# Moving two sets of elementwise adds from GpSimd to VectorE, keeping the last weight blocks, and storing the last tiles from SyncE

### What is the reference?

```python
h   = rmsnorm(x, g_pre_mix)
q, k, v, u = split(h @ w_in)                  # q, k rotated (rope)
attn = sliding_window_attention(q, k, v)      # window 128, sinks
pooled = pool_mix(u)                          # trailing means over 2/4/8/16 positions
mix = concat(rmsnorm(attn), rmsnorm(pooled)) @ w_out
x = x + rmsnorm(mix, g_post_mix)
hf = rmsnorm(x, g_pre_mlp)
ff = square(relu(hf @ w_up)) @ w_down         # 1024 -> 4096 -> 1024
x = x + rmsnorm(ff, g_post_mlp)
gate = sigmoid(x @ w_ple_gate + b_ple_gate)
x = x + gate * (pe @ w_ple)
```

### What does the change do?

The first group's adds of the mix to x move from GpSimd to VectorE, each right behind its multiply. The last group's gate blocks are not fetched again: the blocks of group 4 are used for group 5 as well. The last group's adds of the gated term move to VectorE, and its stores are issued by SyncE. The table PLAN is new throughout; most entries move by a few units of some thousands, and in the first group the squares `m4` now stand among the evictions `ue` of group 1, where they stood behind them.

```diff
+X_DVE = (0,)
...
-    ("oe", 0, 0): (1708.67, 0.35), ("m3", 0, 0): (1742.37, 2.3), ("m4", 0, 0): (1772.98, 1.3),
+    ("oe", 0, 0): (1710.47, 0.35), ("m3", 0, 0): (1744.1, 2.3), ("m4", 0, 0): (1764.37, 0.12),
-    ("qr", 1, 0): (1713.18, 0.12), ("u", 1, 0): (2029.67, 0.73), ("ue", 1, 0): (1764.29, 0.28),
+    ("qr", 1, 0): (1714.48, 0.12), ("u", 1, 0): (2023.79, 0.78), ("ue", 1, 0): (1764.77, 0.24),
...
     blocks = [(k, g, b // 4) for k, g, b in ORDER
-              if k in ("out", "up", "down", "gate") and b % 4 == 0]
+              if k in ("out", "up", "down", "gate") and b % 4 == 0 and (k, g) != ("gate", NG - 1)]
+    assert blocks[-2:] == [("gate", NG - 2, 0), ("gate", NG - 2, 1)]
...
                 elif kind == "gate":
-                    buf = ring_wait(("gate", g, i // 4))
+                    buf = ring_wait(("gate", min(g, NG - 2), i // 4))
...
                 elif kind == "m4":
-                    e.wait_ge(s_x2.sem, s_x2.at[g, i])
+                    e.wait_ge(x2_of(g).sem, x2_of(g).at[g, i])
...
                     e.scalar_tensor_tensor(out=v, in0=v, scalar=gcol[:, 24 + i:25 + i], in1=ps[:, 7, 0:M], op0=ALU.mult,
                                            op1=ALU.mult).then_inc(s_mx.sem, 1)
+                    if g in X_DVE:
+                        e.wait_ge(s_mx.sem, s_mx.at[g, i])
+                        x = x_all(g)[:, i, :]
+                        e.tensor_tensor(out=x, in0=x, in1=v8(mixb, M)[:, i, :], op=ALU.add).then_inc(s_x2v.sem, 1)
...
                     e.scalar_tensor_tensor(out=t, in0=t, scalar=1.0, in1=ps[:, mlp_bank(("ple", g, i)), 0:M], op0=ALU.add,
                                            op1=ALU.mult).then_inc(s_mul.sem, 1)
+                    if g == NG - 1:
+                        e.wait_ge(s_mul.sem, s_mul.at[g, i])
+                        e.wait_ge(s_x3b.sem, s_x3b.at[g, i])
+                        v = v8(ff_of(g), M)[:, i, :]
+                        e.tensor_tensor(out=v, in0=v, in1=t, op=ALU.add).then_inc(s_yl.sem, 1)
...
-                elif kind == "m3":
+                elif kind == "m3" and g not in X_DVE:
...
-                elif kind == "tn":
+                elif kind == "tn" and g < NG - 1:
...
+                elif (kind, g) == ("tn", NG - 1) and i % 2:
+                    M = NC[g]
+                    e.wait_ge(s_yl.sem, s_yl.at[g, i])
+                    e.dma_start(out=y[:, XOFF[g] + (i - 1) * M:XOFF[g] + (i + 1) * M],
+                                in_=ff_of(g)[:, (i - 1) * M:(i + 1) * M]).then_inc(d_yl.sem, 16)
```

More of the change, by code:

```diff
@@ L73 @@
 PLAN = {
-    ("tab", 0, 0): (141.7, 0.0), ("xm", 0, 0): (292.72, 0.0), ("xr", 0, 0): (-85.58, 0.0), ("v", 0, 0): (727.27, 0.0),
-    ("ve", 0, 0): (148.11, 0.0), ("k", 0, 0): (624.09, 0.0), ("kr", 0, 0): (198.29, 0.0), ("cmP", 0, 0): (835.32, 0.0),
-    ("cpr", 0, 0): (179.69, 0.0), ("cmA", 0, 0): (1366.95, 0.0), ("car", 0, 0): (1689.17, 0.0),
[3 rows of a table removed]
-    ("ue", 0, 0): (102.15, 2.51), ("pool", 0, 0): (211.61, 1.01), ("pmm", 0, 0): (769.07, 0.11),
[4 rows of a table removed]
-    ("xb", 0, 0): (3664.72, 5.38), ("gate", 0, 0): (3682.65, 0.23), ("gate", 0, 1): (3690.44, 0.03),
[5 rows of a table removed]
@@ L91 @@
[L91 to L100, removed]
[3 rows of a table removed]
-    ("pool", 1, 0): (1854.26, 0.03), ("pmm", 1, 0): (2200.55, 0.97), ("pe", 1, 0): (2013.87, 1.51),
[4 rows of a table removed]
-    ("gate", 1, 0): (4957.58, 0.33), ("gate", 1, 1): (4965.2, 3.43), ("tn", 1, 0): (4668.76, 0.62),
[5 rows of a table removed]
@@ L115 @@
[L115 to L119, removed]
[3 rows of a table removed]
-    ("pool", 2, 0): (2815.99, 4.83), ("pmm", 2, 0): (3153.85, 0.24), ("pe", 2, 0): (2944.12, 2.57),
[4 rows of a table removed]
@@ L128 @@
-    ("gate", 2, 0): (5665.22, 0.78), ("gate", 2, 1): (5735.72, 1.55), ("tn", 2, 0): (5731.73, 0.73),
[5 rows of a table removed]
[L134 to L138, removed]
[3 rows of a table removed]
@@ L142 @@
-    ("pool", 3, 0): (4171.38, 1.13), ("pmm", 3, 0): (4302.57, 6.03), ("pe", 3, 0): (4298.75, 2.43),
[4 rows of a table removed]
-    ("gate", 3, 0): (7481.43, 3.6), ("gate", 3, 1): (7583.1, 0.08), ("tn", 3, 0): (6856.09, 1.39),
[5 rows of a table removed]
-    ("down", 3, 1): (6403.16, 7.24), ("down", 3, 2): (6487.04, 5.89), ("down", 3, 3): (6694.79, 0.82),
-    ("tab", 4, 0): (4935.04, 0.0), ("xm", 4, 0): (5084.67, 0.0), ("xr", 4, 0): (5080.46, 0.0),
-    ("v", 4, 0): (5186.45, 0.0), ("ve", 4, 0): (5197.9, 0.0), ("k", 4, 0): (5157.32, 0.0),
-    ("kr", 4, 0): (5192.14, 0.0), ("cmP", 4, 0): (5284.6, 0.0), ("cpr", 4, 0): (5256.82, 0.0),
@@ L157 @@
-    ("cmA", 4, 0): (5343.14, 0.0), ("car", 4, 0): (5484.47, 0.0), ("m2", 4, 0): (5754.1, 0.0),
[3 rows of a table removed]
-    ("pool", 4, 0): (5205.74, 1.07), ("pmm", 4, 0): (5267.26, 3.4), ("pe", 4, 0): (5215.46, 5.52),
[4 rows of a table removed]
-    ("gate", 4, 0): (8584.49, 1.02), ("gate", 4, 1): (8907.29, 0.42), ("tn", 4, 0): (8400.06, 3.41),
[5 rows of a table removed]
-    ("down", 4, 1): (7891.98, 1.41), ("down", 4, 2): (7909.12, 0.15), ("down", 4, 3): (7931.83, 0.56),
-    ("tab", 5, 0): (6114.53, 0.0), ("xm", 5, 0): (5929.21, 0.0), ("xr", 5, 0): (6045.27, 0.0),
-    ("v", 5, 0): (6370.42, 0.0), ("ve", 5, 0): (6438.23, 0.0), ("k", 5, 0): (6035.34, 0.0),
@@ L175 @@
-    ("kr", 5, 0): (6194.65, 0.0), ("cmP", 5, 0): (6579.82, 0.0), ("cpr", 5, 0): (6536.65, 0.0),
-    ("cmA", 5, 0): (6761.12, 0.0), ("car", 5, 0): (6668.26, 0.0), ("m2", 5, 0): (7645.47, 0.0),
[3 rows of a table removed]
-    ("pool", 5, 0): (6329.83, 1.27), ("pmm", 5, 0): (6484.36, 3.35), ("pe", 5, 0): (6452.82, 0.11),
[4 rows of a table removed]
-    ("gate", 5, 0): (9143.81, 3.8), ("gate", 5, 1): (9287.78, 0.0), ("tn", 5, 0): (9016.34, 0.15),
[5 rows of a table removed]
-    ("down", 5, 1): (8202.48, 0.02), ("down", 5, 2): (8231.25, 0.4), ("down", 5, 3): (8310.37, 1.08),
+    ("tab", 0, 0): (141.37, 0.0), ("xm", 0, 0): (281.28, 0.0), ("xr", 0, 0): (-85.34, 0.0), ("v", 0, 0): (727.16, 0.0),
@@ new lines @@
+    ("ve", 0, 0): (146.96, 0.0), ("k", 0, 0): (648.77, 0.0), ("kr", 0, 0): (207.77, 0.0), ("cmP", 0, 0): (841.07, 0.0),
+    ("cpr", 0, 0): (179.36, 0.0), ("cmA", 0, 0): (1368.84, 0.0), ("car", 0, 0): (1690.92, 0.0),
[3 rows of a table added]
+    ("ue", 0, 0): (101.83, 2.51), ("pool", 0, 0): (211.29, 1.01), ("pmm", 0, 0): (766.93, 0.11),
[4 rows of a table added]
+    ("xb", 0, 0): (3665.6, 5.38), ("gate", 0, 0): (3683.19, 0.23), ("gate", 0, 1): (3691.29, 0.04),
[5 rows of a table added]
+    ("down", 0, 0): (3212.16, 15.63), ("down", 0, 1): (3446.22, 4.67), ("down", 0, 2): (3496.6, 0.02),
@@ new lines @@
+    ("down", 0, 3): (3497.47, 0.05), ("hs", 0, 0): (-168.53, 0.0), ("hm", 0, 0): (477.38, 0.0),
+    ("hx", 0, 0): (-52.83, 0.0), ("hh", 0, 0): (92.89, 0.0), ("hkr", 0, 0): (186.95, 0.0),
+    ("esk", 0, 0): (616.18, 0.0), ("pwp", 0, 0): (234.97, 0.0), ("wpl", 0, 0): (2171.69, 0.0),
+    ("wpp", 0, 0): (3691.85, 0.0), ("so", 0, 0): (2130.84, 0.0), ("old", 0, 0): (8348.9, 0.0),
+    ("tbs", 0, 0): (91.84, 0.0), ("tbc", 0, 0): (94.77, 0.0), ("cm", 0, 0): (1727.95, 0.65),
+    ("tab", 1, 0): (1669.86, 0.0), ("xm", 1, 0): (964.45, 0.0), ("xr", 1, 0): (1425.83, 0.0),
@@ new lines @@
+    ("v", 1, 0): (2039.18, 0.0), ("ve", 1, 0): (1942.47, 0.0), ("k", 1, 0): (1875.84, 0.0),
+    ("kr", 1, 0): (1784.23, 0.0), ("cmP", 1, 0): (2223.92, 0.0), ("cpr", 1, 0): (2067.09, 0.0),
+    ("cmA", 1, 0): (2245.2, 0.0), ("car", 1, 0): (2133.86, 0.0), ("m2", 1, 0): (2703.36, 0.0),
[3 rows of a table added]
+    ("pool", 1, 0): (1854.75, 0.03), ("pmm", 1, 0): (2201.04, 0.97), ("pe", 1, 0): (2014.64, 1.51),
[4 rows of a table added]
+    ("gate", 1, 0): (4961.85, 0.38), ("gate", 1, 1): (4969.39, 3.38), ("tn", 1, 0): (4671.38, 0.62),
[5 rows of a table added]
+    ("down", 1, 1): (4294.04, 3.36), ("down", 1, 2): (4318.38, 5.73), ("down", 1, 3): (4365.57, 0.16),
@@ new lines @@
+    ("tab", 2, 0): (2703.47, 0.0), ("xm", 2, 0): (2369.64, 0.0), ("xr", 2, 0): (2455.67, 0.0),
+    ("v", 2, 0): (2852.4, 0.0), ("ve", 2, 0): (2842.39, 0.0), ("k", 2, 0): (2739.2, 0.0), ("kr", 2, 0): (2811.12, 0.0),
+    ("cmP", 2, 0): (3227.4, 0.0), ("cpr", 2, 0): (3093.78, 0.0), ("cmA", 2, 0): (3457.08, 0.0),
[14 rows of a table added]
+    ("re", 2, 1): (4864.2, 2.58), ("down", 2, 0): (5110.54, 0.14), ("down", 2, 1): (5258.42, 2.75),
+    ("down", 2, 2): (5277.86, 3.01), ("down", 2, 3): (5311.4, 1.91), ("tab", 3, 0): (3954.03, 0.0),
@@ new lines @@
+    ("xm", 3, 0): (3746.07, 0.0), ("xr", 3, 0): (4100.42, 0.0), ("v", 3, 0): (4241.23, 0.0),
+    ("ve", 3, 0): (4299.23, 0.0), ("k", 3, 0): (4164.77, 0.0), ("kr", 3, 0): (4099.66, 0.0),
+    ("cmP", 3, 0): (4362.52, 0.0), ("cpr", 3, 0): (4325.5, 0.0), ("cmA", 3, 0): (4376.72, 0.0),
[14 rows of a table added]
+    ("re", 3, 1): (5992.05, 1.92), ("down", 3, 0): (5981.03, 7.8), ("down", 3, 1): (6405.83, 7.24),
+    ("down", 3, 2): (6489.71, 5.89), ("down", 3, 3): (6697.46, 0.82), ("tab", 4, 0): (4937.62, 0.0),
```

(31 more changed lines are left out.)

### Where does the old version spend its time?

The page is one execution under the profiler, slowest core; times in us unless marked ns, Lnnn a source line. Parts: engine busy times, 40 slices in busy tenths (PEclk is TensorE's granted clock), DMA queues, the critical chain, the costliest instruction groups (busy, mean ns, idle before and its releaser), DMA issues.

```text
span 919.6 us, 17323 instructions; the slowest of 8 cores (912.1 to 919.6 us)
## 1 busy us (share of the span) xinstructions
PE 803.4 (87%) x5136; PEld 470.9 (51%) x5136; DVE 439.3 (48%) x900; ACT 407.7 (44%) x851; POOL 395.8 (43%) x464
## 2 busy tenths in 40 slices
PE   1655946799787999999899999899999999999985
PEld 0231522356344555655456555456655556668853
DVE  3783795479441154763453593325753334113121
ACT  3146435553543355245555255654354634224342
POOL 4035476156514846024684233654332813210554
PEclk9875886999989999999999999999999999999997
DMA  8999596699878577514586514585435475568993
GB/s 150 179 220 233 132 158 92 189 167 233 217 224 208 219 236 257 204 47 149 184 275 226 184 47 144 185 267 216 160 101 206 172 230 203 207 204 300 288 222 155
DMA packets 28329, 176.79 MB, mean 192 GB/s; under 512 B 4528, under 2 KB 5808, under 8 KB 9904
## 3 DMA queue, kind: packets, MB, share of 16 engines
q1 hardware_dynamic: 20656, 139.63, 44.3%
q0 software_dynamic: 7296, 35.98, 22.5%
q10 hardware_dynamic: 288, 0.08, 0.1%
HBM read 176.00 MB, written 32.90 MB: 227 GB/s over the span
## 4 chain that ended last, share of the span: by engine, by line
PE 74%; DVE 7%; DMA 5%; issue 5%; ACT 4%; POOL 4%; DVEq 0%; POOLq 0%; ACTq 0%; SPq 0%
PE ps L849 25%; PE ps L834 24%; PE ps L814 5%; PE ps L656 3%; PE ps L860 3%; PE ps L670 3%; PE ps L625 3%; POOL accP L615 2%; DMA ring<-scr_gate 2%; PE ps L726 2%; DMA xH<-xin 2%; PE ps L753 1%; DMA ring<-scr_dn 1%; PE ps L776 1%; DVE rt L1233 1%
## 5 line engine op out<-in xcount | busy, mean ns | idle before, releaser
L849 PE MATMUL ps<-h1T,ring 128*128 128x384 bf16 (+1 forms) x1536 | 247.7, 320 | 1.0 <-DMA ring<-scr_dn 1.0
L834 PE MATMUL ps<-rot,ring 128*128 128x384 bf16 (+1 forms) x1440 | 223.0, 316 | 0.2
L849 PEld LDWEIGHTS ps<-h1T,ring 128*128 128x128 bf16 x1536 | 148.8, 98 | 97.0 <-issue 16.7
L834 PEld LDWEIGHTS ps<-rot,ring 128*128 128x128 bf16 x1440 | 140.6, 98 | 81.5 <-issue 2.4
L1341 DVE TENSOR_TENSOR h1T<-hr 128x384 bf16<-128x384 bf16 (+1 forms) x192 | 84.4, 452 | 161.5 <-ACT hr L1035 160.8
L1035 ACT ACTIVATE hr<-ps 128x384 bf16<-128x384 f32 (+1 forms) x192 | 89.8, 472 | 110.6 <-PE ps L834 76.1
L615 POOL TENSOR_TENSOR accP<-accP,sq 128x384 f32<-128x384 f32 (+1 forms) x102 | 99.5, 976 | 66.8 <-ACT sq L888 53.6
L615 POOL TENSOR_TENSOR accB<-accB,sq 128x384 f32<-128x384 f32 (+1 forms) x42 | 41.2, 981 | 196.2 <-ACT sq L888 194.8
L860 PE MATMUL ps<-rot,ring 128*128 128x384 bf16 (+1 forms) x384 | 70.3, 325 | 5.9 <-DMA ring<-scr_gate 2.1
L1429 POOL TENSOR_TENSOR xbuf<-xbuf,mixb 128x384 f32<-128x384 f32 (+1 forms) x48 | 46.6, 1004 | 47.4 <-DVE mixb L1321 47.4
L1352 DVE SCALAR_TENSOR_TENSOR th<-th,ps 128x384 f32<-128x384 f32 (+1 forms) x48 | 25.6, 532 | 80.3 <-ACT th L1065 80.2
(11 more groups left out here) (184 smaller groups left out, 987.7 us busy)
## 6 DMA issues: line engine op xcount, KB each, us to landing
ring<-scr_dn SPq DMA_DIRECT2D x42, 1024.0 KB, 5.1
ring<-scr_up SPq DMA_DIRECT2D x40, 1024.0 KB, 5.3
ring<-scr_gate SPq DMA_DIRECT2D x12, 1024.0 KB, 5.2
ring<-scr_out SPq DMA_DIRECT2D x9, 1024.0 KB, 4.9
y<-ff POOLq DMA_DIRECT2D x20, 384.0 KB, 5.0
xbuf<-xin SPq DMA_DIRECT2D x4, 1536.0 KB, 9.3
ring<-w_down POOLq DMA_DIRECT2D x6, 1024.0 KB, 11.9
scr_dn<-ring SPq DMA_DIRECT2D x6, 1024.0 KB, 6.0
```

The source lines that it names most:

```text
L834: last = e.matmul(ps[:, mlp_bank((kind, g, i)), 0:M], lhsT=buf[:, k * 512 + (i % 4) * 128:k * 512 + (i % 4) * 128 + 128], rhs=rot_of(g, M) ...
L849: last = e.matmul(ps[:, bank, 0:M], lhsT=buf[:, k * 128:(k + 1) * 128], rhs=h1T[:, k, 0:M], start=(k == 0), stop=(k == 31))
```

### How fast was the old version?

| | |
|---|---|
| median of 3 runs (lowest, highest) | 921.03 us (918.54, 943.13) |
| profiled execution, its time | 921.17 us |
| its span on the slowest core (core 7) | 919.6 us |
| busy: TensorE, its weight loads | 803.4 us (87%), 470.9 us |
| busy: VectorE, ScalarE, GpSimd | 439.3, 407.7, 395.8 us |
| chain that ended last | TensorE 74%, VectorE 7%, DMA 5%, issue 5%, ScalarE 4%, GpSimd 4% |
| TensorE busy, 40 slices, in tenths | 1655946799787999999899999899999999999985 |
| granted clock, 40 slices, in tenths | 9875886999989999999999999999999999999997 |

### Did it help?

The edit saved 0.63% of the run time.

The changed kernel took 914.66 us (median of 8 runs), the kernel before 920.17 us. The ratio is 0.9937, with a 95% interval of 0.9916 to 0.9958; that is 5.8 us of 920.17 (920.17 x 0.0063).

The account below looks back on a forecast made before the run. The kernel was taken as bound by TensorE nearly everywhere, so only its waits count: 921.0 us less 1 us for the first group's adds and 3.5 us at the end gives 916.5 us, range 911.5 to 921.

Parts of the forecast that it names:

- the adds and the stores leave GpSimd: End of the kernel: last adds go to VectorE and stores leave GpSimd's queue, about 0.7 us together.
- the hop: Behind the last multiply: with the add on VectorE, one engine-to-engine hop and about 0.3 us less.
- the issue of the stores: At the end: GpSimd had to issue stores between its adds; counted within the about 0.7 us.
- the largest term, for the kept blocks: At the end: TensorE's wait for the last gate weights goes, 2.1 us, plus up to 1 us of clock.
- The clock's part: Last group's gate matmuls: with less idle time the clock may hold, up to 1 us for two gate groups.
- The first group's adds: First group: sum of squares some 7 us sooner, mostly lost to VectorE's delayed next-group work; 1 us gained, give or take 3.
- GpSimd and VectorE were to hinder each other: First group: VectorE's two-operand adds and pooling take 1.18 us while GpSimd adds, 0.57 us otherwise.
- the way to a slower time: First group: VectorE multiplies and adds near 2 us each beside GpSimd's accumulation, pooling about 6 us late; 923.5 us total.

### Why was the prediction right, and which terms were mis-sized?

**The main cause of the gain** is that GpSimd has nothing left to do near the end of the program. The program ends when all engines have come to its end, and each closes its queue with an instruction that the trace calls DRAIN; GpSimd's takes 5.0 to 5.9 us (VectorE's takes 0.43 us, ScalarE's 0.49 us, SyncE's 0.01 us). Before, GpSimd's last instruction was the store issued at 913.54 us, its DRAIN ran from 913.5 to 919.4 us, and the span ended at 919.6 us, 6.64 us behind the last add. In the changed kernel its last one is the store of the group before, over 10 us from the end; the DRAIN is over before the last adds are made, and the end comes 2.39 us behind the last add, once SyncE's store has landed. That is 4.25 of the 5.8 us measured, the same on every core. It was shown by six kernels. From the last add to the end it took:

- 5.2 us with the stores moved to SyncE but the adds left on GpSimd;
- 6.6 us with the adds moved and the stores left;
- 4.1 us with three of four stores left;
- 5.4 us with all moved and one memset of 0.09 us put behind the last add;
- 5.3 us with a mere wait on a semaphore instead of the memset;
- 2.4 us with all moved.

In the five kernels in which GpSimd is late, as in the kernel before, the span ended 0.23 us behind the end of GpSimd's DRAIN on every core; in the changed kernel that DRAIN had ended 5.8 to 5.9 us ahead of the end. So it is neither the add nor the store by itself, nor the landing of data (1.3 to 1.5 us of waiting wherever SyncE issued the last store), but any instruction late in GpSimd's queue: in every trace the DRAIN began with GpSimd's last instruction or just behind it. With only a wait ahead of it the DRAIN still took 4.96 us; why it takes so long on GpSimd and not on the others stays open.

Point by point:

- *The sum forecast 916.5 us, 4.5 us less than the 921.0 us then on record; the gain measured was 5.8 us, the time 914.66 us.* The direction and the order of size were right. The mis-sized term is the last one: the adds and the stores leave GpSimd, about 0.7 us together. It measured 1.0 us up to the last add (13.0 to 12.0 us) and 4.25 us behind it. The 1.0 us belongs to the adds: with only the stores moved this stretch was 12.7 to 12.9 us on the cores whose weights came in time, with only the stores put back 11.8 to 12.0 us. The prediction counted the hop and the issue of the stores, and put nothing at all between the last store and the end of the program. The trace had it: the last store, issued at 913.54 us, had landed by 915.9 us, 3.7 us ahead of the span's end at 919.6 us, and SyncE's queue waited 3.6 us at the closing line. That the total still lay well inside the range is in part luck: the largest term, for the kept blocks, was too high, and made up for some of what the last one lacked.
- *The kept gate blocks were to bring 2.1 us plus up to 1 us of clock.* This was read on core 7, where the last gate weights came 2.1 us late. On five of the eight cores the stretch from the last group's first norm multiply to its first gate matmul was 15.0 to 15.4 us already; only cores 3, 5 and 7 took 16.7 to 16.8 us. The median of the cores gained 0.25 us, those three about 1.7 us, and as the slowest core sets the time, the term was nearly right for that execution and too high as an average. With the blocks fetched again in the changed kernel, two of cores 4 to 7 were 0.9 to 1.0 us late. The clock's part was real but smaller: on core 7 the granted clock was 0.70 in the 3 us from 899 us before, and 1.00 in the 3 us from 892 us after, and the cores with the wait needed 13.5 to 13.6 us to the last add instead of 13.0 us.
- *The first group's adds were to bring 1 us: the sum of squares ready 7 us sooner, most of it lost to VectorE's later rotary and pooling work.* The stretch from the first multiply of the mix to the first multiply of the pre-MLP norm measured 1.1 us less (29.94 to 28.84 us), and both halves were seen: GpSimd had the sum 7.8 us sooner (12.1 against 19.9 us behind the first multiply), TensorE waited 9.4 us for the rotary work and reached the sum at 20.4 us instead of 20.2 us. But the number was right by luck, for a wrong reason. With the adds put back on GpSimd and only the new order kept, the stretch is 28.35 us: the order, in which ScalarE squares ahead of the next group's evictions, brings 1.6 us, and the adds on VectorE cost 0.5 us of that. The step that failed is the one that gave the 1 us to the adds. The adds in the old order were not run, so the two together are shown only in this one way.
- *GpSimd and VectorE were to hinder each other at 0.57 against 1.18 us.* VectorE's adds of the pooling step behind GpSimd's last accumulation ran in 0.56 to 0.58 us, where the same lines had 1.16 to 1.18 us while GpSimd accumulated. The eight moved adds took 0.56 us while GpSimd was idle and 0.64 to 0.65 us beside its accumulation, so the way to a slower time, pairs of near 2 us, did not come: a pair took 1.19 to 1.28 us. The Trainium skill, page SBUF — State Buffer, section "Who interferes with whom", says that a VectorE instruction with two SBUF inputs contends with a GpSimd instruction that reads SBUF, and that the order of issue decides which of them is blocked. The trace agrees with it in the pooling adds (1.18 against 0.57 us); the moved adds start when GpSimd's running accumulation has some 0.2 us left, and lose under 0.1 us.

The granted clock in the first group's stretch shows why a wait of TensorE there is dear, and where the 1.1 us came from. This is the changed kernel on core 0, by stretch (the columns are the stretch, its length, busy time and count of TensorE, its loads, VectorE, ScalarE and GpSimd, the granted clock, the DMA share and GB/s):

```profile
111.00:124.00 13.00, 3.62 (x23) 1.96 (x20) 12.17 (x24) 4.94 (x10) 7.47 (x7) 0.82 1.18 182
124.00:130.00 6.00, 5.95 (x28) 3.22 (x29) 5.15 (x11) 0.98 (x2) 0.10 (x1) 0.54 1.14 154
130.00:141.00 11.00, 6.36 (x43) 2.15 (x41) 4.42 (x11) 7.81 (x16) 3.84 (x5) 0.79 0.89 115
```

TensorE had waited 9.42 us for VectorE, and then its 16 projection matmuls took 5.28 us at a granted clock of 0.54, near the lower of its two levels, 1.2 GHz; before the change, without such a wait ahead of them, the same 16 took 2.76 us, at a granted clock of 1.00. Before, the long wait stood later, close ahead of the sum of squares. TensorE's wait there, then its work on the sum, before the change on core 7:

```profile
132.52 0.61 PE L726 MATMUL ps<-qT,kT 32*128 32x256 bf16 x4 [7.49 <-ACT PT L980]
134.97:136.60 1.63, 1.63 (x4) 0.55 (x6) 1.42 (x3) 0.00 (x0) 0.00 (x0) 0.50 1.36 146
```

and in the changed kernel on core 0:

```profile
132.44:133.35 0.91, 0.91 (x4) 0.33 (x3) 0.77 (x2) 0.60 (x1) 0.00 (x0) 1.00 2.30 342
```

The sum ran at a granted clock of 0.50 before and of 1.00 after; since its long wait TensorE had by then worked with no gap above 1 us. From the start of the sum to the first pooling matmul it took 2.52 us before and 1.45 us after (median of the cores). So in the changed kernel the shorter stretch comes from the clock behind the sum and not from an earlier sum; with the adds on GpSimd in the new order it comes from the earlier sum (18.6 us) at the low clock (1.62 us for the sum).

### What carries over to other kernels?

Look behind the last arithmetic of a profile: the time from the last add to the end of the span is a stage of its own, and its price depends on which engine stops last. On this kernel GpSimd should have its last instruction, a wait included, some 3 us ahead of the last add, or some 4 us if it is the issue of a store. Of the 4.25 us behind the last add, moving the stores without the adds gave 1.4 us and moving the adds without the stores gave nothing. When a change moves work and the order together, run the order alone before crediting the work.

### What did the runs show of the hardware that was not expected?

- GpSimd closes its queue with a DRAIN that took 4.96 us behind a bare wait, 5.08 us with a memset of 128 x 1, 5.73 us with an add and 5.55 to 5.88 us with a store, against 0.43 us on VectorE, 0.49 us on ScalarE and 0.5 to 1.1 us on TensorE. So the end of the program came 5.2 us behind the end of GpSimd's late wait, memset or add, and 6.1 us behind the start of a late store. The other engines fit within 2.4 us of the last add in the changed kernel, store included.
- The profile puts this wait of SyncE down to TensorE's queue ("SPq L618 <- PEq L618: 3.6"), which had been idle for over 8 us. A releaser at the program's closing line can't be trusted; the lengths of the DRAINs at that line tell which engine is meant.
- A fetch that is late on some cores only shows in a profile of one core as a cost of all: 2.1 us on core 7, nothing on core 0.
